# Queries turned by VectorE on two places, earlier evictions, and last rows scaled and stored in another split

## The edit

On places 0 and 1 (`VROT`) VectorE turns the r units straight from PSUM, with the same six operations, and ScalarE and GpSimd have no part in it; on the other places the copy `raw` has two buffers in place of one. In a step with more than two units to evict, ScalarE evicts all but the last two between the two exponentials. VectorE evicts a step's units before it clears the masked part of the exponentials. In the last rows three of eight chunks are scaled by ScalarE and five by VectorE, and SyncE issues all their stores. Tiles of the attention are as wide as the widest group of the place, and the ring for the residual has up to eight buffers on more places.

```diff
+VROT = (0, 1)
+LAST_ACT = (1, 3, 5)
...
-        self.raw = zsb(az, "raw", [512])
+        self.raw = [] if self.VROT else [zsb(az, "raw%d" % i, [max(self.blocks)]) for i in range(2)]
...
-    take(b_, (V if kind == "q" else A, u))
+    if kind == "r" and C.VROT:
+        take(b_, (V, ("turn", p, u[2])))
+    else:
+        take(b_, (V if kind == "q" else A, u))
...
-    pe.wait_ge(*P.of("r", p, g))
+    pe.wait_ge(*(V if C.VROT else P).of("r", p, g))
...
-    if kind == "q":
+    if kind == "q" or (kind == "r" and C.VROT):
...
-        if C.r_before(p, u[2]) is not None:
-            act.wait_ge(*P.of("r", *C.r_before(p, u[2])))
-        act.e.activation(out=C.raw[:, 0:b - a], in_=C.cut(b_, u[2]), func=AF.Copy, scale=1.0).then_inc(*A(u))
+        if C.r_before(p, u[2], 2) is not None:
+            act.wait_ge(*P.of("r", *C.r_before(p, u[2], 2)))
+        act.e.activation(out=C.raw[C.r_nth(p, u[2]) % 2][:, 0:b - a], in_=C.cut(b_, u[2]), func=AF.Copy, scale=1.0).then_inc(*A(u))
...
+        made = C.units_at[x - 1] if x else []
+        soon = max(0, len(made) - 2)
         for i, (j, off, m1) in enumerate(ti):
             act.wait_ge(*T.of("qk", x, i))
             if x >= 2 and i < len(C.step(x - 2)[2]):
                 act.wait_ge(*V.of("sum", x - 2, i))
             act.e.activation(out=C.PT[2 * (x % 2) + i][:, :, off:w], in_=C.psum[:, 2 * i:2 * i + 2, off:w], func=AF.Exp,
                              scale=ATTN_SCALE).then_inc(*A(("exp", x, i)))
-        if x > 0:
-            for u in C.units_at[x - 1]:
-                act_evict(C, act, u)
+            if i == 0:
+                for u in made[:soon]:
+                    act_evict(C, act, u)
+        for u in made[soon:]:
+            act_evict(C, act, u)
...
-            for c in range(1, 8, 2):
+            for c in LAST_ACT:
                 h_ = C.HB[c][:, t_, :]
                 act.wait_ge(*V.of("gf", c, t_))
                 act.e.activation(out=h_, in_=h_, func=AF.Copy, scale=f_[:, 10:11]).then_inc(*A(("fin_b", t_, c)))
-                act.wait_ge(*A.of("fin_b", t_, c))
-                act.e.dma_start(out=C.d["outB"][t_ * 128:(t_ + 1) * 128, c * 512:(c + 1) * 512], in_=h_).then_inc(*C.outb[1]("end"))
 
...
+    T, V = C.T, C.V
+    if u[0] == "r" and C.VROT:
+        _, p, g = u
+        a, b = C.GRP[g]
+        w = b - a
+        ps = C.cut(C.bank_of[u], g)
+        dve.wait_ge(*T.of(*u))
+        if C.r_before(p, g, 1) is not None:
+            dve.wait_ge(*V.of("r", *C.r_before(p, g, 1)))
+        dve_tt(dve, C.qt[:, 0, 0:w], ps, C.CSQ[:, 0, a:b], ALU.mult).then_inc(*V())
+        for r in range(0, 128, 32):
+            o = r + 32 if r % 64 == 0 else r - 32
+            dve_tt(dve, C.qt[o:o + 32, 1, 0:w], ps[r:r + 32], C.CSQ[r:r + 32, 1, a:b], ALU.mult).then_inc(*V(("turn", p, g)))
+        dve.wait_ge(*V.of("turn", p, g))
+        if p >= 2:
+            x = C.last_x(p - 2, g)
+            dve.wait_ge(*T.of("qk", x, len(C.step(x)[2]) - 1))
+        dve_tt(dve, C.QR[p % 2][:, a:b], C.qt[:, 0, 0:w], C.qt[:, 1, 0:w], ALU.add).then_inc(*V(u))
...
+        made = C.units_at[x - 1] if x else []
+        for u in made:
+            dve_evict(C, dve, u)
         for i, off, m1 in C.masked(x):
             dve.wait_ge(*A.of("exp", x, i))
             dve.e.memset(C.PT[2 * (x % 2) + i][64:128, :, off:m1], 0.0).then_inc(*V(("ms", x, i)))
-        if x > 0:
-            for u in C.units_at[x - 1]:
-                dve_evict(C, dve, u)
+        for u in made:
+            if u[0] == "s" and u[2]:
+                dve_finish(C, dve, u[1])
...
-                if later:
+                if later and later[0][0] < 7:
...
-                for c in range(0, 8, 2):
+                for c in range(8):
+                    if c in LAST_ACT:
+                        continue
                     h_ = C.HB[c][:, t_, :]
+                    if c == 7:
+                        gain(7, t_)
+                        dve.wait_ge(*V.of("gf", 7, t_))
                     dve.e.tensor_scalar(out=h_, in0=h_, scalar1=C.fst[t_][:, 10:11], scalar2=None, op0=ALU.mult).then_inc(*V(("fin_b", t_, c)))
             continue
...
-        if kind == "r":
+        if kind == "r" and not C.VROT:
             a, b = C.GRP[u[2]]
             w = b - a
+            raw = C.raw[C.r_nth(p, u[2]) % 2]
             pool.wait_ge(*A.of(*u))
-            pool.e.tensor_tensor(out=C.qt[:, 0, 0:w], in0=C.raw[:, 0:w], in1=C.CSQ[:, 0, a:b], op=ALU.mult).then_inc(*C.P())
+            if C.r_before(p, u[2], 1) is not None:
+                pool.wait_ge(*C.P.of("r", *C.r_before(p, u[2], 1)))
+            pool.e.tensor_tensor(out=C.qt[:, 0, 0:w], in0=raw[:, 0:w], in1=C.CSQ[:, 0, a:b], op=ALU.mult).then_inc(*C.P())
...
-                for c in range(0, 8, 2):
-                    sp.wait_ge(*V.of("fin_b", t_, c))
+                for c in range(8):
+                    sp.wait_ge(*(A if c in LAST_ACT else V).of("fin_b", t_, c))
                     sp.e.dma_start(out=d["outB"][t_ * 128:(t_ + 1) * 128, c * 512:(c + 1) * 512], in_=C.HB[c][:, t_, :]).then_inc(*C.outb[0]("end"))
```

More of the change, by code:

```diff
@@ L204, in place_tiles @@
     def place_tiles(self):
+        self.VROT = self.place in VROT
         n, n2, eP, eT, nA, nB = self.n, self.n2, self.eP, self.eT, self.nA, self.nB
@@ L300, in place_tiles @@
         self.KC = [zsb(az, "KC%d" % i, [2, 512], BF16) for i in range(self.NKC)]
-        self.ACC = zsb(az, "ACC", [2, 512])
-        self.ls = zsb(az, "ls", [2, 512], F32R)
-        self.rl = zsb(az, "rl", [2, 512])
+        self.ACC = zsb(az, "ACC", [2, max(self.blocks)])
+        self.ls = zsb(az, "ls", [2, max(self.blocks)], F32R)
+        self.rl = zsb(az, "rl", [2, max(self.blocks)])
         self.NOC = 2 if self.s0 == 0 else 1
-        self.OC = [zsb(az, "OC%d" % i, [2, 512]) for i in range(self.NOC)]
-        self.raw = zsb(az, "raw", [512])
-        self.qt = zsb(az, "qt", [2, 512])
+        self.OC = [zsb(az, "OC%d" % i, [2, max(self.blocks)]) for i in range(self.NOC)]
+        self.raw = [] if self.VROT else [zsb(az, "raw%d" % i, [max(self.blocks)]) for i in range(2)]
+        self.qt = zsb(az, "qt", [2, max(self.blocks)])
         self.QN = [zsb(az, "QN%d" % i, [2, n], BF16) for i in range(2)]
         self.QR = [zsb(az, "QR%d" % i, [n], BF16) for i in range(2)]
-        self.PT = [zsb(az, "PT%d" % i, [2, 512], BF16) for i in range(4)]
+        self.PT = [zsb(az, "PT%d" % i, [2, max(self.blocks)], BF16) for i in range(4)]
         self.onesr = zsb(az, "onesr", [128], F32R)
@@ L343, in place_tiles @@
         self.XR = []
-        while len(self.XR) < (6 if nA == 560 else 8) and max([b - a for a, b in xbz.left()] + [0]) >= 2048:
+        while len(self.XR) < (6 if nA < 640 and self.s0 and self.NG == 3 else 8) and max([b - a for a, b in xbz.left()] + [0]) >= 2048:
             self.XR.append(zsb(xbz, "XR%d" % len(self.XR), [512]))
@@ L401, in counts @@
         self.outa = ring("outa", NOA)
-        self.outb = ring("outb", 2)
+        self.outb = ring("outb", 1)
     def cut(self, b_, g):
@@ L554, in plan_attention, with r_nth, r_before @@
         self.WCE = max(1, int(NS * 0.85) // 64)
-    def r_before(self, p, g):
+    def r_nth(self, p, g):
+        return [u for u in self.first_units + self.unit_order if u[0] == "r"].index(("r", p, g))
+    def r_before(self, p, g, back):
         us = [u for u in self.first_units + self.unit_order if u[0] == "r"]
         i = us.index(("r", p, g))
-        return us[i - 1][1:] if i else None
+        return us[i - back][1:] if i >= back else None
     def last_of(self, kinds, p):
@@ L1544, in dve_evict @@
 def dve_evict(C, dve, u):
-    if u[0] == "s" and u[2]:
-        dve_finish(C, dve, u[1])
+    T, V = C.T, C.V
[16 more added lines that the diff above has]
+        dve_tt(dve, C.QR[p % 2][:, a:b], C.qt[:, 0, 0:w], C.qt[:, 1, 0:w], ALU.add).then_inc(*V(u))
     if u[0] != "q":
         return
-    T, V = C.T, C.V
     _, p, g, h = u
@@ L1617, in dve_attention @@
             dve.e.memset(C.PT[2 * (x % 2) + i][64:128, :, off:m1], 0.0).then_inc(*V(("ms", x, i)))
-        if x > 0:
-            for u in C.units_at[x - 1]:
-                dve_evict(C, dve, u)
+        for u in made:
+            if u[0] == "s" and u[2]:
+                dve_finish(C, dve, u[1])
     dve_sums(C, dve, C.NS - 1)
     for u in C.units_at[C.NS - 1]:
-        dve_evict(C, dve, u)
+        assert u[0] == "s"
+        if u[2]:
+            dve_finish(C, dve, u[1])
     dve_finish(C, dve, C.NGB - 1)
@@ L1797, in after @@
                 pool.wait_ge(*C.P.now())
-                pool.e.tensor_tensor(out=C.qt[o:o + 32, 1, 0:w], in0=C.raw[r:r + 32, 0:w], in1=C.CSQ[r:r + 32, 1, a:b], op=ALU.mult).then_inc(*C.P())
+                pool.e.tensor_tensor(out=C.qt[o:o + 32, 1, 0:w], in0=raw[r:r + 32, 0:w], in1=C.CSQ[r:r + 32, 1, a:b], op=ALU.mult).then_inc(*C.P())
             pool.wait_ge(*C.P.now())
@@ L2024, in sp_program @@
     sp.wait_ge(*C.outb[0].of("end"))
-    sp.wait_ge(*C.outb[1].of("end"))
```

## What the kernel has to compute

```python
def hybrid_layer(x, g_in, w_in, conv_w, q_norm_g, w_uq, kv_norm_g, w_ukv, w_out, cos, sin):
    xn = rmsnorm(x, g_in)                                   # x: (2, 4096, 4096) float32
    gB, gC, h, z_conv, c_q, c_kv, k_rope, z_attn = split(xn @ w_in)
    y_conv = gB * causal_short_conv(gC * h, conv_w) * silu(z_conv)
    q = (rmsnorm(c_q, q_norm_g) @ w_uq).reshape(b, s, 16, 192)
    q_nope, q_pe = q[..., :128], q[..., 128:]
    k_nope, v = split((rmsnorm(c_kv, kv_norm_g) @ w_ukv).reshape(b, s, 16, 256))
    q_pe, k_pe = apply_rope(q_pe, cos, sin), apply_rope(k_rope, cos, sin)
    attn = chunk_causal_attention([q_nope, q_pe], [k_nope, k_pe], v)   # chunks of 64
    y = concatenate([y_conv, attn * silu(z_attn)])
    return x + y @ w_out
...
out = rmsnorm(hybrid_layer(...), g_final)
```

## Baseline

| | |
|---|---|
| time, median of 3 runs | 2536.89 us |
| lowest run | 2536.74 us |
| profiled execution, its own time | 2535.88 us |
| its span (slowest core) | 2534.3 us |
| cores 0 and 4 (place 0) | 2534.3 and 2534.3 us |
| cores 1 and 5 (place 1) | 2516.1 and 2523.1 us |
| cores 2 and 6 (place 2) | 2488.7 and 2483.8 us |
| cores 3 and 7 (place 3) | 2493.1 and 2477.2 us |
| PE busy on core 0 | 2430.7 us, 96% |
| VectorE, ScalarE, GpSimd busy on core 0 | 47%, 21%, 9% |

### Its profile

One profiled execution on the slowest core, in us unless ns is written; L12 is line 12 of the kernel. 1 busy time (PEld: TensorE's weight loads), 2 busy tenths in 40 slices (PEclk: granted clock), 3 DMA queues, 4 the chain that ended last, 5 costly groups with the idle time before them and its releaser, 6 DMA issues.

```text
span 2534.3 us, 37511 instructions; the slowest of 8 cores (2477.2 to 2534.3 us)
## 1 busy us (share of the span) xinstructions
PE 2430.7 (96%) x14326; PEld 1352.8 (53%) x14326; DVE 1182.2 (47%) x1545; ACT 543.1 (21%) x1053; POOL 238.0 (9%) x257
## 2 busy tenths in 40 slices
PE   6999999999999999999999999987888999999997
PEld 3555555555555555555555555444444566665443
DVE  4646766444544455443336333376666411124224
ACT  5872100000000000001001101455556200001013
POOL 1000000000000000000000000565556000000000
PEclk9999999999999999999999999999999999999999
DMA  8963444444444554440334445499996454448976
GB/s 169 247 155 84 139 137 138 144 148 155 140 146 143 157 157 141 128 116 25 117 117 133 133 115 119 73 131 128 131 134 136 154 154 144 143 144 251 318 247 208
DMA packets 127086, 373.76 MB, mean 147 GB/s; under 512 B 13616, under 2 KB 19376, under 8 KB 126640
## 3 DMA queue, kind: packets, MB, share of 16 engines
q1 hardware_dynamic: 106976, 311.81, 40.3%
q0 software_dynamic: 17616, 55.20, 15.7%
q10 hardware_dynamic: 2304, 4.20, 0.5%
HBM read 401.13 MB, written 58.79 MB: 181 GB/s over the span
## 4 chain that ended last, share of the span: by engine, by line
PE 88%; DMA 5%; DVE 2%; issue 2%; ACT 2%; POOL 1%; SPq 0%; ACTq 0%; POOLq 0%; DVEq 0%
PE ps L633 87%; DMA WQ_a<-w_uq_t 3%; PE ps L820 1%; POOL qt_a L1798 1%; DVE HB_a L1268 0%; DMA XG<-x_own 0%; ACT HB_a L1249 0%; DMA stg_a<-w_in_t 0%; ACT rl_a L1166 0%; DMA ust<-w_in_t 0%; DMA YB_a<-ysp 0%; SPq L1988 0%; ACTq L1251 0%; POOLq L2050 0%; POOL qt_a L1794 0%
## 5 line engine op out<-in xcount | busy, mean ns | idle before, releaser
L633 PE MATMUL ps<-XG,ws_a 128*128 128x360 bf16 (+2 forms) x7296 | 1272.7, 337 | 1.0 <-DVE ws_a L1268 1.0
L633 PEld LDWEIGHTS ps<-XG,ws_a 128*128 128x128 bf16 x7296 | 713.8, 98 | 554.8 <-issue 1.6
L1268 DVE TENSOR_TENSOR ws_a<-stg_a,g_in 128x1024 bf16<-128x1024 f32 x304 | 358.3, 1220 | 169.3 <-DMA stg_a<-w_in_t 169.3
L633 PE MATMUL ps<-XG,uw_a 128*128 128x360 bf16 (+1 forms) x1152 | 206.4, 342 | 24.9 <-DMA XG<-x_own 20.0
L633 PEld LDWEIGHTS ps<-XG,uw_a 128*128 128x128 bf16 x1152 | 113.3, 99 | 117.5 <-issue 33.1
L633 PE MATMUL ps<-YA_a,WO_a 128*128 128x360 bf16 x1024 | 159.4, 316 | 0.0
L633 PE MATMUL ps<-G_a,WO_a 128*128 128x360 bf16 x1024 | 158.8, 316 | 0.0
L633 PE MATMUL ps<-CQG_a,WQ_a 128*128 128x360 bf16 (+1 forms) x576 | 117.5, 360 | 31.1 <-DMA WQ_a<-w_uq_t 25.1
L1268 DVE TENSOR_TENSOR ACC_a<-ACC_a,PT_a 128x1024 f32<-128x1024 f32 (+7 forms) x128 | 133.5, 1043 | 22.9 <-ACT PT_a L1204 14.7
L1204 ACT ACTIVATE PT_a<-ps 128x1024 bf16<-128x1024 f32 (+7 forms) x152 | 106.6, 747 | 123.8 <-PE ps L820 63.4
L633 PEld LDWEIGHTS ps<-G_a,WO_a 128*128 128x128 bf16 x1024 | 100.2, 98 | 56.0
(11 more groups left out here) (152 smaller groups left out, 1799.6 us busy)
## 6 DMA issues: line engine op xcount, KB each, us to landing
stg_a<-w_in_t SPq DMA_DIRECT2D x304, 512.0 KB, 5.5
WO_a<-wbf SPq DMA_DIRECT2D x128, 512.0 KB, 4.3
wbf<-w_out_t POOLq DMA_DIRECT2D x64, 512.0 KB, 19.2
XA_a<-x_own SPq DMA_DIRECT2D x32, 360.0 KB, 4.2
outA<-HA_a SPq DMA_DIRECT2D x32, 360.0 KB, 13.4
ust<-w_in_t SPq DMA_DIRECT2D x21, 512.0 KB, 9.9
XG<-x_own POOLq DMA_DIRECT2D x15, 616.0 KB, 12.3
wst_a<-w_ckv SPq DMA_DIRECT2D x16, 576.0 KB, 5.4
```

Source lines behind the costliest of these rows:

```text
L633: return pe.e.matmul(o, l, r, start=start, stop=stop, skip_group_check=True)
L1268: return dve.e.tensor_tensor(out=o, in0=a, in1=b, op=op)
```

## Timing with the edit

Change in run time: +0.32%.

The changed kernel is slower: the ratio to the kernel before is 1.0032, with a 95% interval of 1.0021 to 1.0043, about 8 us. (The medians over all 12 runs of each, 2549.18 and 2537.36 us, also hold executions in which one or both halves of the chip ran slower, which the ratio leaves out.) The profiled execution of the changed kernel took 2545.01 us.

The account below looks back on a forecast made before the run. TensorE was taken to bound every core, the slowest setting the time: place 0, 2534 - 25 - 4 = 2505 us; place 1, 2523 - 2 - 4 = 2517 us of span, hence 2518.5 us of time, range 2502 to 2535.

Parts of the forecast that it names:

- the query weights and the banks behind the logarithm: Attention on place 0 (cores 0 and 4): 25 of 49 us of TensorE waits, 25.1 and 23.8 on core 0, come back.
- a gain of 2 us: Attention on place 1 (cores 1 and 5): VectorE just short of full, ScalarE's copies gone, some bank waits saved; 2 us gained.
- The strongest way to the other side: Attention on place 1: VectorE becomes the bound, its sums hold back the exponentials by 5 per cent; kernel takes 2545 us.
- 4 us saved on every core: Last rows: scaling split between ScalarE and VectorE ends some 5.5 us after the last eviction, saving 4 us per core.
- my reading of VectorE's load: Attention on place 1: turns add 70 us over some 530, 13 per cent on top of 82, leaving VectorE just short of full.

## Review

### Why the prediction was wrong

The kernel took about 8 us more (ratio 1.0032), where 2518.5 us, 18 us less, were forecast. The forecast failed on both places that set the time.

**The main cause** is the turn of the queries on VectorE. It holds one of the two PSUM banks of the units while it runs, and what TensorE needs next stands behind it in VectorE's order. With the turns given back to GpSimd and all else kept, the attention of place 1 took 552 us in place of 591 and 587, and the slower core of that place ended at 2500 us, not 2543. On place 0, which sets the time as well, the same move brought little: 397 and 399 us of attention without it, 400 and 405 with it. That kernel was level with the one before (ratio 1.0011, 0.9996 to 1.0025).

**Place 0: the query weights and the banks behind the logarithm.** The prediction counted 25.1 us of waits for query weights and 23.8 us for banks that the softmax logarithm frees, and expected 25 of these 49 us back. This step failed. The two waits did shrink, from 54.3 us (25.1 and, over the whole attention, 29.2) to 18.0 us on core 0, more than I had counted. But a turn reads its PSUM bank in five operations (3.56 us at 512 columns) and only then is one of the two unit banks free; TensorE waited 39.0 us for it, a wait that I put at nothing. The attention became 7 us longer. I had asked whether VectorE has room (65 of 100 us busy) and not how long it holds what TensorE needs next. With a copy by ScalarE that frees the bank, and the same turns on VectorE, the attention fell to 378 and 379 us from the 400 and 402 of the run that differed in the copy alone. That is 15 and 20 us less than in the kernel before, of the 25 forecast.

**Place 1: "a gain of 2 us".** This step failed too: the attention grew by 25.0 and 20.6 us in the profiled executions, the span by about 15 us over the medians. The early evictions, with the rest that is not the turn, brought 14 and 15 us of attention, where I allowed some of the bank waits. The turn added its operations (0.69 us each at 512 columns, as I read it; 0.45 and not 0.38 at 280), but VectorE did not fill up: 82 of 100 us were to become some 95 and became 80. What was missing is the order. The diff shows the clearing of the masked exponentials moved behind the evictions; I listed it and did not price it. TensorE waited 19.7 us for the clearing, 2.4 us once a pass, and after each such stop ran 3.4 us at half its clock (core 1). With the clearing done by ScalarE the attention took 575 us in place of 591; with the clearing ahead of the turn, 577. Missing here too was the bank: on core 1 a stretch of 10.2 us at half clock began within one stop of 3.1 us for the first turn's bank. Of the 39 us that the turn costs core 1, the clearing explains about 16. The other 23 are 13 us more of stops, 9.0 us of them for a turn's bank, 7 us of half the low clock, and 3 us that neither accounts for; how much of the remaining stops is due to VectorE's order stays open.

**The strongest way to the other side** gave 2545 us, what the profiled execution took, but by luck: its reason did not hold, VectorE as the bound and its sums holding back the exponentials. VectorE was less busy on core 1 than before (321.8 against 330.2 of 400 us), and with the turns given back, 39 us faster in the attention, it was busier (341.1). Its sums held ScalarE for 33.5 us on core 1, against 28.9 before. It is the place of the long operation in VectorE's order and the bank that it holds, not the amount of work.

**The end: "4 us saved on every core".** The scaling was ready 5.2 us after the last eviction (forecast 5.5), but SyncE issues the eight stores of a row block in 4.4 us, so the last store went out 7.1 us after the eviction (9.7 before), and its way to the end varied between 5.3 and 9.4 us over cores 0, 1, 4 and 5. From that eviction to the end of the span these cores took 13.7 to 16.2 us before and 13.0 to 16.8 us with the change. Over the same cores of all five kernels with the new end the mean is 13.3 us, and 14.8 over the two with the old one: a gain of about 1.5 us, so the term was too large.

### What to carry to other kernels

Before moving work to an engine with idle time, write down what stands behind it in that engine's order and which buffer it holds while it runs. Four microseconds in one piece can stop TensorE although the engine is busy only 65 to 80 per cent. Look at the length of the stops as well as their sum: on core 1 the stops had grown by 7.7 us, and the low clock, most of it with stops of 2.4 and 3.1 us, cost 18.8 us.

Where several cores are within 20 us of each other, forecast each of them, and look at more than one execution: the profiled span of core 1 before, 2516 us, was 10 us below the median of its others. Here one place traded waits for a new one and lost 7 us, another lost 21 to 25 us of attention, and the 23 us that a core of a third place gained moved nothing.

### What the runs showed of the hardware

VectorE's operations between SBUF tiles became faster when GpSimd stopped turning. On core 1, 1600 to 2000 us, the additions of the exponentials and the conversion of their sums, before and then after (count, busy us and mean ns of one):

```profile
L1268 DVE TENSOR_TENSOR ACC_b<-ACC_b,PT_b 128x1024 f32<-128x1024 f32 x84 | 115.5, 1375 | 6.6 <-ACT PT_b L1204 0.5
...
L1602 DVE CAST ls_b<-ACC_b 128x1024 fp32r<-128x1024 f32 x6 | 9.4, 1574 | 0.6
```

```profile
L1280 DVE TENSOR_TENSOR ACC_b<-ACC_b,PT_b 128x1024 f32<-128x1024 f32 x84 | 102.8, 1223 | 6.8 <-DVE ACC_b L1280 0.5
...
L1629 DVE CAST ls_b<-ACC_b 128x1024 fp32r<-128x1024 f32 x5 | 3.5, 694 | 0.5
```

The addition went from 1375 to 1223 ns and the conversion of the sums, which reads and writes SBUF, from 1574 to 694 ns; with the turns given back to GpSimd they took 1373 and 1576 ns again. The multiplications `QN_b` of 280 columns, which read PSUM, took 447 and 448 ns. Over the attention VectorE's durations sum to 455.6 us before and 467.1 us after on core 1, only 11.5 us more for turns that by their rows are about 76 us (8 passes of 6 x 0.69 and 2 x 6 x 0.45 us). That is the term that my reading of VectorE's load lacked. The Trainium skill ("SBUF — State Buffer", "SBUF: two separate sides") says that VectorE and GpSimd share a pair of ports which one instruction holds for itself, when VectorE reads two inputs in SBUF or runs in a mode that takes two ports. These rows agree with it in direction: the addition has two inputs in SBUF. The conversion has one; whether it ran in such a mode, no run here shows.
